# A fused projection trunk on one core: VectorE multiplies branch B's products by sigmoids from SBUF load buffers instead of a PSUM copy, and work moves inside units 30, 36, 40 and 41

## The chip, the cores and the metric

The kernel runs on one core of one Trainium2 chip. The metric is device microseconds (us) of one execution; three executions of the kernel before took 1065.69, 1066.88 and 1069.13 us, median 1066.88 us.

## What is computed

One layer of a hybrid convolution trunk on 1024 prompt rows plus 16 meta rows and 8 sample rows, all in float32, with 1024 channels. Cut to what matters here:

```
proj = rmsnorm(h) @ w_in                      # 1024 x 9216
a_val, a_glu, a_gate, b_h, b_c, b_b, b_gate, m_a, m_b = split(proj)
c_a = layernorm(dwconv31(a_val * sigmoid(a_glu)) + bias)
y_a = silu(c_a) * silu(a_gate)
y_b = b_b * dwconv3(b_c * b_h) * silu(b_gate)
merged = sigmoid(m_a) * (y_a @ w_pa) + sigmoid(m_b) * (y_b @ w_pb)
out = rmsnorm(h + merged @ w_out)
```

The change concerns `sigmoid(m_b) * (y_b @ w_pb)` ("branch B's products by sigmoids") and the layernorm and gate steps of `y_a`.

## The kernel before

The big products are done in **units**. A unit u (0 to 43, `UNITS`) makes two blocks of 128 output columns ("p" and "q") over all tokens, each token range cut into two halves, by a seven-product scheme of Strassen's kind: slots s = 0 to 6, each 24 matmuls on TensorE (PE) with fp32r operands, of which each operand is split into a high and a low part. Unit kinds: agate, glu, short and gate (u = 0 to 24), then mix and agate (u = 25 to 35, numbered n = 0 to 10 by `late(u)`), then pb (u = 36 to 39, index i = 0 to 3: `y_b @ w_pb`) and pa (u = 40 to 43: `y_a @ w_pa`). NZ = 36 and NPB = 40 are the first units of the last two phases, where the right operand changes: `load_quad`, `load_x22`, `x_sum`, `x_high` and `x_low` make the seven operand combinations of the new phase, and slot s of units 36 and 40 waits for `x_low(p, s)`.

Every engine runs its own list, written out by hand as one loop over u. Engines meet through semaphores alone, so an instruction that waits holds all that stands behind it on its engine.

- PE: slot s of unit u waits in `slot_waits`. Slot 0 waits for `c11` of unit u-1, slot 1 for `c12` of u-1, slot 2 for `first_product(u)`, slot 3 for the last results of u-1 (`freed`), slot 4 for `third_product(u)`, slot 5 for `fourth_product(u)`, slot 6 for `c22(u)`.
- ScalarE (ACT) copies products 0, 2 and 3 out of PSUM (`first_product` line 1121, `third_product` 1151, `fourth_product` 1166), rounds weights (`w_hi`, 998) and operands (`x_high`, 1014), applies the functions (`act_first` 1180, `act_late` 1195, `act_last` 1210) and the silu of the layernorm (`norm_swish`, 1272). In pb units it also runs `stage_sigmoids` (1189): it copies a row of sigmoids of 128x516 from a load buffer in SBUF (`sgb` or `sgb_late`, loaded in turn by `load_sgb(k)`, k = 3i + 0, 1, 2) into `sgc`, two parts of the PSUM tensor `spare`.
- VectorE (DVE) adds products in PSUM to them (`c11` 1684, `c22` 1690, `c12` 1695), multiplies in pb units by `sgc` (`after_c11` 1702, `after_c22` 1716, `after_c12` 1740) and by a row in `g3` (`after_c21` 1775), sums weight blocks (`weight_sum`, 1677, steps 0 to 3), makes operands (`x_sum` 1519, `x_low` 1482), and in late units runs `normalize_c` (1797, 1799) and `gate_c` (1805) over rows of 128x1032. In pa units `merge` (1707, 1709) multiplies by sigmoids and adds branch B.
- GpSimd (POOL) makes the low parts of weights (`w_lo`, 931): step n of unit u+1 after `w_hi` of it.
- SyncE (SP) issues loads and spills in a list of its own, each after its waits: `load_rb11` 454, `load_rb21` 462, `load_rb22` 479, `load_u13` 444, `load_sgb` 613, `load_sg2` 620, `spill_pb1` 624, `spill_pbq2` 628, `spill_pbq1` 632, `spill_pb2` 636, `load_quad` 591, `load_x22` 597, `load_siga` 645, `load_old` 658.

Three waits matter in the pb units. `load_rb21(u+2)` waits for the last weight sum of unit u+1, which DVE makes in unit u. `first_product`, `third_product` and `fourth_product` of a pb unit wait until the spills of the unit before have left `g3` and `g1`. And `load_sgb(k)` waits until its buffer is free:

```python
                else:
                    sp.wait_ge(sgc_ready, k - 1)
                src = (m_spill[:, 2 * m, 0:HY], m_spill[:, 2 * m + 1, HY:TOK], m_spill[:, 2 * m + 1, 0:HY])[n]
                sp.dma_start(sgbs[k % 2][:, :], src).then_inc(sgb_in[k % 2], 16)
```

## Time and profile before

| | before |
|---|---|
| runs shown, us | 1065.69, 1066.88, 1069.13 (median 1066.88) |
| profiled execution, us | 1073.57 |
| its span (first to last instruction), us | 1071.7 |
| mean granted TensorE clock | 0.991 |
| PE busy | 1029.4 us (96%) |
| DVE busy | 828.3 us (77%) |
| POOL busy | 512.9 us (48%) |
| ACT busy | 472.4 us (44%) |

Busy time is the time in which an engine worked, as a share of the span. A timeline row gives the start, the time that the row covers, the engine, the source line, the operation with its output and inputs, and in brackets how long the engine had been idle before it and which instruction ended that. A row "x3" joins three instructions. For SP the time of a row is that of issuing a DMA, not of the transfer.

### The profile page before, as it was taken

The numbers are of one execution on the slowest core, as the hardware profiler recorded it, in microseconds if no ns is written. First come the engines' busy times: TensorE is split into PE (matmuls) and PEld (weight loads), VectorE is DVE, ScalarE is ACT, GpSimd is POOL, SyncE is SP. The second block draws the span as 40 slices with busy tenths as digits, with TensorE's granted clock in tenths as the row PEclk, the third lists the DMA queues.
The fourth block names the chain that finished last, engine by engine and source line by source line (L and its number), as shares of the span: only waits on it lengthen the run. The fifth ranks groups of instructions, "written<-read, shape, count | busy, mean of one in ns | idle before, by whom it ended". The sixth has DMA issues, their size and how long they took to land. (4 is left out here: it accounts for less than half of the span.)

```text
span 1071.7 us, 19851 instructions
## 1 busy us (share of the span) xinstructions
PE 1029.4 (96%) x7948; PEld 1001.4 (93%) x7948; DVE 828.3 (77%) x906; ACT 472.4 (44%) x725; POOL 512.9 (48%) x369
## 2 busy tenths in 40 slices
PE   5898999999999999999999999899998999999997
PEld 5898999999999999999999999899998999998885
DVE  6779989899898989999896575875595398765533
ACT  7752443433444343344334556457463355232311
POOL 3155665656656565565664554345573445420000
PEclk9999999999999999999999999999999999999999
DMA  8675756666665675666557455574945836455321
GB/s 269 162 167 143 180 143 161 171 146 163 168 169 145 153 180 136 173 162 170 139 147 231 147 175 173 184 255 164 307 150 166 278 109 208 146 201 177 118 80 40
DMA packets 183535, 181.03 MB, mean 169 GB/s; under 512 B 9135, under 2 KB 145455, under 8 KB 182404
## 3 DMA queue, kind: packets, MB, share of 16 engines
q1 hardware_dynamic: 168468, 152.50, 44.2%
q0 software_dynamic: 14976, 27.27, 14.2%
q8 instruction: 63, 1.03, 0.4%
q14 instruction: 28, 0.23, 0.1%
HBM read 118.46 MB, written 35.00 MB: 143 GB/s over the span
## 5 line engine op out<-in xcount | busy, mean ns | idle before, releaser
L2040 PE MATMUL pp<-xop,wop 128*128 128x262 f32 (+1 forms) x7224 | 894.6, 286 | 23.2 <-DVE big L1690 7.1
L2040 PEld LDWEIGHTS pp<-xop,wop 128*128 128x128 f32 x7224 | 887.4, 190 | 28.3 <-issue 24.8
L931 POOL TENSOR_TENSOR wop<-ring,wop 128x512 fp32r<-128x512 f32 (+1 forms) x256 | 436.9, 1713 | 397.5 <-ACT wop L998 390.2
L998 ACT ACTIVATE wop<-ring 128x512 fp32r<-128x512 f32 (+1 forms) x262 | 181.6, 700 | 227.4 <-PE pp L2040 217.6
L1588 DVE SCALAR_TENSOR_TENSOR big<-big,cst 128x513 f32<-128x513 f32 x112 | 110.5, 987 | 0.8
L2200 PE MATMUL pp<-xop,wop 128*128 128x512 f32 x384 | 89.2, 394 | 0.0
L2200 PEld LDWEIGHTS pp<-xop,wop 128*128 128x128 f32 x384 | 72.0, 188 | 16.8
L1599 DVE SCALAR_TENSOR_TENSOR spare<-big,tap_sum,spare 128x512 f32<-128x512 f32 x112 | 83.8, 748 | 0.3
L1588 DVE SCALAR_TENSOR_TENSOR spare<-big,cst,spare 128x512 f32<-128x512 f32 x112 | 83.6, 747 | 0.0
L1690 DVE TENSOR_TENSOR big<-big,pp 128x524 f32<-128x524 f32 (+1 forms) x43 | 29.9, 696 | 52.8 <-PE pp L2040 50.6
L1677 DVE TENSOR_TENSOR ring<-ring 128x512 f32<-128x512 f32 x68 | 64.6, 990 | 0.2 <-DMA ring<-in_w_pb_dram 0.2
L1151 ACT ACTIVATE big<-pp 128x524 f32<-128x524 f32 (+1 forms) x43 | 26.1, 608 | 74.5 <-PE pp L2040 64.3
L1684 DVE TENSOR_TENSOR big<-pp,big 128x524 f32<-128x524 f32 (+1 forms) x43 | 30.0, 697 | 37.2 <-PE pp L2040 30.5
L1695 DVE TENSOR_TENSOR big<-pp,big 128x524 f32<-128x524 f32 (+1 forms) x43 | 30.0, 697 | 29.0 <-PE pp L2040 29.0
L1121 ACT ACTIVATE big<-pp 128x524 f32<-128x524 f32 (+1 forms) x43 | 26.1, 607 | 59.0 <-PE pp L2040 52.0
L1482 DVE TENSOR_TENSOR xop<-big,xop 128x2064 fp32r<-128x2064 f32 (+1 forms) x18 | 45.1, 2519 | 1.8 <-ACT xop L1014 1.8
L1166 ACT ACTIVATE big<-pp 128x524 f32<-128x524 f32 (+1 forms) x43 | 25.8, 599 | 37.4 <-PE pp L2040 37.4
L1014 ACT ACTIVATE xop<-big 128x2064 fp32r<-128x2064 f32 (+1 forms) x18 | 34.7, 1931 | 11.0 <-PE pp L2040 8.2
L1519 DVE TENSOR_TENSOR big<-big 128x2064 f32<-128x2064 f32 (+1 forms) x12 | 33.1, 2759 | 0.1
L910 POOL DMA_DIRECT2D ring<-ring x26 | 23.3, 897 | 16.1 <-DMA ring<-in_w_in_dram 16.1
L1309 ACT ACTIVATE y_stage<-y_stage 128x1024 f32<-128x1024 f32 (+1 forms) x9 | 9.6, 1062 | 45.7 <-DVE y_stage L1996 39.6
L915 POOL DMA_DIRECT2D ring<-ring x26 | 22.5, 867 | 14.8 <-DMA ring<-ring 6.9
(128 smaller groups left out, 715.9 us busy)
## 6 DMA issues: line engine op xcount, KB each, us to landing
ring<-in_w_in_dram SPq DMA_DIRECT2D x222, 256.0 KB, 3.4
ring<-ring POOLq DMA_DIRECT2D x104, 256.0 KB, 4.4
big<-c_spill SPq DMA_DIRECT2D x16, 516.0 KB, 5.2
big<-yb_spill SPq DMA_DIRECT2D x5, 1032.0 KB, 8.4
big<-ya_spill SPq DMA_DIRECT2D x5, 1032.0 KB, 9.4
m_spill<-big SPq DMA_DIRECT2D x16, 262.0 KB, 4.3
yb_spill<-big SPq DMA_DIRECT2D x8, 516.0 KB, 5.3
c_spill<-big SPq DMA_DIRECT2D x8, 516.0 KB, 4.5
```

The source lines that it names most:

```text
L931: G.tensor_tensor(wop[:, s0:s1, 1, :], raw, f(wop[:, s0:s1, 0, :]), ALU.subtract).then_inc(wlo, 1)
L998: A.activation(wop[:, s0:s1, 0, :], raw, ACT.Copy).then_inc(whi, 1)
L1014: A.activation(xview(p, s, 0), x_src(p, s), ACT.Copy).then_inc(xhi, 1)
L1482: V.tensor_tensor(xview(p, s, 1), x_src(p, s), f(xview(p, s, 0)), ALU.subtract).then_inc(xlo, 1)
L1519: V.tensor_tensor(out, x, y, op).then_inc(xsum, 1)
L1588: ins = V.scalar_tensor_tensor(out=out, in0=u(tap, n), scalar=const(j, tap), in1=out, op0=ALU.mult, op1=ALU.add)
L1599: ins = V.scalar_tensor_tensor(out=acc_s, in0=acc_u[:, i:i + HALF], scalar=tap_sum[:, j, i:i + 1], in1=acc_s if i else odd, op0=ALU.mult, ...
L1677: V.tensor_tensor(out, x, y, ALU.add).then_inc(usum, 1)
L1684: V.tensor_tensor(dst, psum_half(u, 1), dst, ALU.add).then_inc(ev, 1)
L1695: V.tensor_tensor(dst, psum_half(u, 5), dst, ALU.subtract).then_inc(ev, 1)
L2040: last = T.matmul(out, wop[:, s, wp, P * k:P * (k + 1)], xop[s][:, xp, k, n * ch:n * (ch + 1)], start=(s in FRESH and k == 0 and m == 0), ...
L2200: last = T.matmul(pp[(t + 2) % 3][:, h, :], tile_op(t, xp)[:, k, :], xop[2 * h + wp][:, k // KH, k % KH, 0:512], start=(k == 2 and m == 0) ...
```

## The change

1. `stage_sigmoids`, its twelve ACT copies and the PSUM tensor view `sgc` go. DVE's three multiplies of a pb unit read the sigmoids from `sgb` or `sgb_late` (SBUF) and wait themselves for the load (`sigmoids_in`).
2. A load buffer is now free only when DVE has multiplied. So `load_sgb(k)` waits for the multiply of k - 2, and the loads stand later in SP's list: k = 3i + 1 at the start of unit i (for i > 0), k = 3i + 2 behind `spill_pb1(i)`, k = 3i + 3 at the unit's end.
3. Unit 30 (n = 5): on DVE `c11` now stands before `normalize_c(1)`, and `c22` before `gate_c(0)` and `normalize_c(2)`; on ACT `norm_swish(0)` moves behind the weight roundings.
4. Units 36 and 40: two of the three weight sums for the next unit stand before `c22`, only the last behind it.
5. Unit 40: `load_old(0)` is issued before `load_rb21(42)`, not before `load_rb22(42)` (its data is used by the merges that stand in units 40 and 41).

```diff
-                    sp.wait_ge(sgc_ready, k - 1)
+                    sp.wait_ge(pb_step, 4 * ((k - 2) // 3) + (k - 2) % 3 + 1)
...
-                if kind == "pb":
-                    load_sgb(3 * i + 2)
+                if kind == "pb" and i:
+                    load_sgb(3 * i + 1)
...
+                if u == NPB:
+                    load_old(0)
                 if ahead:
                     load_rb21(u + 2)
...
-                if u == NPB:
-                    load_old(0)
-                if kind == "pb" and i < 3:
-                    load_sgb(3 * i + 3)
+                if kind == "pb":
+                    load_sgb(3 * i + 2)
...
                     if i < 3:
-                        load_sgb(3 * i + 4)
+                        load_sgb(3 * i + 3)
...
-            def stage_sigmoids(m, n):
-                k = 3 * m + n
-                act.wait_ge(sgb_in[k % 2], 16 * (k // 2 + 1))
...
-                A.activation(sgc, sgbs[k % 2][:, :].rearrange("p (c w) -> p c w", w=CY), ACT.Copy).then_inc(sgc_ready, 1)
...
-                if kind == "pb":
-                    stage_sigmoids(i, 1)
...
-                if n == 5:
-                    norm_swish(0)
...
                 if n == 5:
+                    norm_swish(0)
                     norm_swish(1)
                     norm_swish(2)
...
+            def sigmoids_in(k):
+                dve.wait_ge(sgb_in[k % 2], 16 * (k // 2 + 1))
+
+            def sigmoids(k):
+                return sgbs[k % 2][:, :].rearrange("p (c w) -> p c w", w=CY)
...
-                    dve.wait_ge(sgc_ready, 3 * i + 1)
-                    V.tensor_tensor(half(g3, u, 0), half(g3, u, 0), sgc, ALU.mult).then_inc(pb_step, 1)
+                    sigmoids_in(3 * i + 0)
+                    V.tensor_tensor(half(g3, u, 0), half(g3, u, 0), sigmoids(3 * i + 0), ALU.mult).then_inc(pb_step, 1)
...
-                if n == 5:
-                    normalize_c(1)
...
                 c11(u)
+                if n == 5:
+                    normalize_c(1)
...
-                if VSUM <= u + 1 < NU and u not in (NZ, NPB):
-                    for step in (1, 2, 3):
+                if VSUM <= u + 1 < NU:
+                    for step in (1, 2) if u in (NZ, NPB) else (1, 2, 3):
                         weight_sum(u + 1, step)
...
                 if u in (NZ, NPB):
-                    for step in (1, 2, 3):
-                        weight_sum(u + 1, step)
+                    weight_sum(u + 1, 3)
...
+                if n == 5:
+                    gate_c(0)
+                    normalize_c(2)
```

DVE's list around unit 30, before and then with the change (the change's lines stand 12 to 18 lower: `c11` is 1666, `c22` 1672, `weight_sum` 1659, `normalize_c` 1785 and 1787, `gate_c` 1793):

```order
L1677 TENSOR_TENSOR ring<-ring 128x512
L1797 TENSOR_TENSOR big<-big 128x1032
L1799 TENSOR_TENSOR big<-big 128x1032
L1684 TENSOR_TENSOR big<-pp,big 128x524
L1677 TENSOR_TENSOR ring<-ring 128x512 x3
L1805 TENSOR_TENSOR big<-big 128x1032
L1797 TENSOR_TENSOR big<-big 128x1032
L1799 TENSOR_TENSOR big<-big 128x1032
L1690 TENSOR_TENSOR big<-big,pp 128x524
```

```order
L1659 TENSOR_TENSOR ring<-ring 128x512
L1666 TENSOR_TENSOR big<-pp,big 128x524
L1785 TENSOR_TENSOR big<-big 128x1032
L1787 TENSOR_TENSOR big<-big 128x1032
L1659 TENSOR_TENSOR ring<-ring 128x512 x3
L1672 TENSOR_TENSOR big<-big,pp 128x524
L1793 TENSOR_TENSOR big<-big 128x1032
L1785 TENSOR_TENSOR big<-big 128x1032
L1787 TENSOR_TENSOR big<-big 128x1032
```

`c11` now has one row of the layernorm less ahead of it, and `c22` one gate and one row less; all four row operations now stand between `c22` and what follows it.

DVE's list in unit 36, from `x_low(1, 5)` to the last multiply, before and then with the change (1464 is now `x_low`, 1690, 1704 and 1728 the multiplies):

```order
L1482 TENSOR_TENSOR xop<-big,xop 128x4x516
L1702 TENSOR_TENSOR big<-big,spare 128x516
L1690 TENSOR_TENSOR big<-big,pp 128x516
L1482 TENSOR_TENSOR xop<-big,xop 128x4x516
L1716 TENSOR_TENSOR big<-big,spare 128x516
L1677 TENSOR_TENSOR ring<-ring 128x512 x3
L1695 TENSOR_TENSOR big<-pp,big 128x516
L1740 TENSOR_TENSOR big<-big,spare 128x516
```

```order
L1464 TENSOR_TENSOR xop<-big,xop 128x4x516
L1690 TENSOR_TENSOR big<-big,sgb 128x516
L1659 TENSOR_TENSOR ring<-ring 128x512 x2
L1672 TENSOR_TENSOR big<-big,pp 128x516
L1464 TENSOR_TENSOR xop<-big,xop 128x4x516
L1704 TENSOR_TENSOR big<-big,sgb_late 128x516
L1659 TENSOR_TENSOR ring<-ring 128x512
L1677 TENSOR_TENSOR big<-pp,big 128x516
L1728 TENSOR_TENSOR big<-big,sgb 128x516
```

Two weight sums now stand between `x_low(1, 5)` and `x_low(1, 6)`, and the multiplies name the load buffers.

SP's list in unit 37, from the load of sigmoids ahead of the first pair of `load_quad` to the one behind the second pair, before and then with the change (all lines 2 to 3 lower: 611 is `load_sgb`, 588 `load_quad`, 622 `spill_pb1`):

```order
L613 DMA sgb_late<-m_spill 128x516
L591 DMA big<-ya_spill 128x4x516 x2
L454 DMA ring<-in_w_pb_dram 128x4x128
L620 DMA big<-m_spill 128x516
L462 DMA ring<-in_w_pb_dram 128x4x128
L624 DMA mb_spill<-big 128x516
L591 DMA big<-ya_spill 128x4x516 x2
L613 DMA sgb<-m_spill 128x516
```

```order
L611 DMA sgb<-m_spill 128x516
L588 DMA big<-ya_spill 128x4x516 x2
L451 DMA ring<-in_w_pb_dram 128x4x128
L618 DMA big<-m_spill 128x516
L459 DMA ring<-in_w_pb_dram 128x4x128
L622 DMA mb_spill<-big 128x516
L588 DMA big<-ya_spill 128x4x516 x2
L611 DMA sgb_late<-m_spill 128x516
```

The places of the loads look alike, but what they load has moved by one: before, the load ahead of the first `load_quad` pair is k = 5 and the one behind the second pair k = 6; with the change they are k = 4 and k = 5.

## Rows read from the trace of the kernel before

**Rows 1.** First part of the page: busy time, share, instructions.
```profile
PE 1029.4 (96%) x7948; PEld 1001.4 (93%) x7948; DVE 828.3 (77%) x906; ACT 472.4 (44%) x725; POOL 512.9 (48%) x369
```
**Rows 2.** Timeline of PE: start us, us, instructions [idle before <-releaser].
```profile
676.36 3.15 PE L2040 MATMUL pp<-xop,wop 128*128 128x262 f32 x24 [1.06 <-ACT big L1166]
683.29 112.74 PE L2040 MATMUL pp<-xop,wop 128*128 128x262 f32 x912 [3.78 <-DVE big L1690]
797.10 8.92 PE L2040 MATMUL pp<-xop,wop 128*128 128x258 f32 x72 [1.07 <-ACT big L1121]
807.65 3.15 PE L2040 MATMUL pp<-xop,wop 128*128 128x258 f32 x24 [1.63 <-ACT big L1166]
811.77 14.73 PE L2040 MATMUL pp<-xop,wop 128*128 128x258 f32 x120 [0.97 <-issue]
828.13 14.73 PE L2040 MATMUL pp<-xop,wop 128*128 128x258 f32 x120 [1.62 <-ACT big L1151]
845.22 37.93 PE L2040 MATMUL pp<-xop,wop 128*128 128x258 f32 x312 [2.36 <-ACT big L1121]
...
888.09 24.15 PE L2040 MATMUL pp<-xop,wop 128*128 128x258 f32 x192 [1.64 <-ACT big L1121]
914.58 54.11 PE L2040 MATMUL pp<-xop,wop 128*128 128x258 f32 x432 [2.35 <-DVE big L1707]
```
**Rows 3.** Timeline of DVE in unit 30.
```profile
670.80 1.22 DVE L1797 TENSOR_TENSOR big<-big 128x1032 f32<-128x1032 f32 x1
...
673.21 0.70 DVE L1684 TENSOR_TENSOR big<-pp,big 128x524 f32<-128x524 f32 x1
...
676.91 2.33 DVE L1797 TENSOR_TENSOR big<-big 128x1032 f32<-128x1032 f32 x1
679.27 3.27 DVE L1799 TENSOR_TENSOR big<-big 128x1032 f32<-128x1032 f32 x1
682.46 0.69 DVE L1690 TENSOR_TENSOR big<-big,pp 128x524 f32<-128x524 f32 x1
```
**Rows 4.** Timeline of ACT in unit 30.
```profile
674.49 1.24 ACT L1272 ACTIVATE big<-big,cst 128x1032 f32<-128x1032 f32 x1
675.63 0.59 ACT L1166 ACTIVATE big<-pp 128x524 f32<-128x524 f32 x1
```
**Rows 5.** Timeline of DVE and POOL in unit 42, where both work in SBUF.
```profile
943.63 4.28 POOL L931 TENSOR_TENSOR wop<-ring,wop 128x1024 fp32r<-128x1024 f32 x2 [1.53 <-ACT wop L998]
943.98 2.78 DVE L1709 TENSOR_TENSOR big<-big 128x516 f32<-128x516 f32 x1
946.68 1.78 DVE L1707 TENSOR_TENSOR big<-big 128x516 f32<-128x516 f32 x1
```
**Rows 6.** DVE's groups by form: one of the multiplies that reads PSUM.
```profile
L1740 DVE TENSOR_TENSOR big<-big,spare 128x516 f32<-128x516 f32 x4 | 2.8, 692 | 2.4 <-ACT spare L1189 2.4
```
**Rows 7.** Timeline of SP in units 36 and 37.
```profile
814.15 0.38 SPq L462 DMA_DIRECT2D ring<-in_w_pb_dram  x1
...
833.13 2.38 SPq L613 DMA_DIRECT2D sgb<-m_spill  x1
```
**Rows 8.** Line 613, the loads of sigmoids: issue to landing.
```profile
DMA to landing us min/median/max: 2.8/5.6/10.8
```
**Rows 9.** Line 632, the spills that `third_product` waits for: issue to landing.
```profile
DMA to landing us min/median/max: 4.3/6.3/7.8
```
**Rows 10.** Timeline of ACT in units 37 and 38.
```profile
827.38 0.60 ACT L1151 ACTIVATE big<-pp 128x516 f32<-128x516 f32 x1 [5.93 <-DMA mb_spill<-big]
...
843.95 0.61 ACT L1189 ACTIVATE spare<-sgb 128x516 f32<-128x516 f32 x1 [6.16 <-DMA sgb<-m_spill]
```
**Rows 11.** Windows: stretch, its length, busy us by engine (x instructions), PE clock, DMA share, GB/s.
```profile
828.13:845.22 17.09, 14.73 (x121) 14.55 (x121) 4.11 (x7) 5.48 (x10) 6.66 (x4) 1.00 1.07 388
```
**Rows 12.** Timeline of DVE in units 40 and 41.
```profile
897.65 2.30 DVE L1482 TENSOR_TENSOR xop<-big,xop 128x2064 fp32r<-128x2064 f32 x1
...
907.35 0.97 DVE L1707 TENSOR_TENSOR big<-big 128x516 f32<-128x516 f32 x1 [4.98 <-issue]
```

More of the change, by code:

```diff
@@ L278, in decoder_step @@
         spare = [spare_pair[:, 0, :], spare_pair[:, 1, :]]
-        sgc = spare_pair[:, :, 0:CY]
         acc_b, acc_s = spare[0][:, 0:HALF], spare[1][:, 0:HALF]
@@ L311, in decoder_step @@
         ga_in, ys_step, ya_step, nswish = [sem("ga_in0"), sem("ga_in1")], sem("ys_step"), sem("ya_step"), sem("nswish")
-        sgc_ready = sem("sgc_ready")
         sgb_in = [sem("sgb_in0"), sem("sgb_in1")]
@@ L1180, in act_first @@
                     A.activation(src, src, ACT.Sigmoid if kind == "mix" else ACT.Silu).then_inc(late_step, 1)
-            def stage_sigmoids(m, n):
-                k = 3 * m + n
-                act.wait_ge(sgb_in[k % 2], 16 * (k // 2 + 1))
-                if n:
-                    act.wait_ge(pb_step, 4 * m + n)
-                else:
-                    wait(act, pb_step, 4 * m - 1)
-                A.activation(sgc, sgbs[k % 2][:, :].rearrange("p (c w) -> p c w", w=CY), ACT.Copy).then_inc(sgc_ready, 1)
             def act_late(u, h):
@@ L1421, in _ @@
                     square_row(3)
-                if kind == "pb":
-                    stage_sigmoids(i, 2)
                 if n >= 0:
@@ L1442, in _ @@
                     std_row(2)
-                if more and UNITS[v][0] == "pb":
-                    stage_sigmoids(UNITS[v][1], 0)
             merged_late(0)
@@ L1714, in after_c22 @@
                     dve.wait_ge(ev, snap_at(u, 1))
-                    dve.wait_ge(sgc_ready, 3 * i + 2)
-                    V.tensor_tensor(half(g1, u, 1), half(g1, u, 1), sgc, ALU.mult).then_inc(pb_step, 1)
+                    sigmoids_in(3 * i + 1)
+                    V.tensor_tensor(half(g1, u, 1), half(g1, u, 1), sigmoids(3 * i + 1), ALU.mult).then_inc(pb_step, 1)
                 if kind == "pa" and i:
@@ L1738, in after_c12 @@
                     dve.wait_ge(ev, snap_at(u, 2))
-                    dve.wait_ge(sgc_ready, 3 * i + 3)
-                    V.tensor_tensor(half(g1, u, 0), half(g1, u, 0), sgc, ALU.mult).then_inc(pb_step, 1)
+                    sigmoids_in(3 * i + 2)
+                    V.tensor_tensor(half(g1, u, 0), half(g1, u, 0), sigmoids(3 * i + 2), ALU.mult).then_inc(pb_step, 1)
                 if kind == "pa":
@@ L1899, in _ @@
                     add_square(7)
-                if n == 5:
-                    gate_c(0)
-                    normalize_c(2)
                 if n == 6:
```

## The prediction

> **What bounds the kernel now.** I read the page's busy line first: PE works 96% of the span and no other engine more than 77% [rows 1]. So work taken off ACT or DVE is worth nothing by itself; only what PE stands still for can be won. The second view is therefore PE's timeline, where the brackets are its stalls and the releaser says who was late. The stalls between 660 and 968 us are in [rows 2]: unit 30 (1.06 and 3.78 us), unit 36 (1.07, 1.63, 0.97), unit 37 (1.62), unit 38 (2.36), and units 40 and 41 (1.64, 2.35). Their sum is 16.5 us, and that is the most that this change could give. A slot of PE lasts 2.95 us (five slots, x120, in 14.73 us [rows 2]), which is the unit of time below. The third view is the timelines of DVE, ACT and SP ahead of each stall.
>
> One more fact decides much of what follows. Where a VectorE operation with both inputs in SBUF meets a POOL operation, one of them stands still: in unit 42 a 128x516 add takes 2.78 us and the multiply after it 1.78 us [rows 5], while a multiply with one input in PSUM takes 0.69 us in every pb unit [rows 6]. The two excesses, 2.1 and 1.1 us, are what one POOL product of 128x1024 and one of 128x512 cost DVE. The start times show that whoever waits goes first when the other ends, so the two alternate.
>
> **The change part by part.**
>
> *The twelve copies go.* Each is 0.6 us of ACT [rows 10]; ACT is busy 44% [rows 1], so only those count that stood ahead of a late `first_product` or `fourth_product`; they are priced below, stall by stall. The twelve multiplies now have both inputs in SBUF. Unhindered I take 0.69 us as before [rows 6]; against POOL each can take up to 2.78 [rows 5]. In units 37 to 39 the weight sums behind them already pay that wait and DVE idles several slots per unit, so there I take nothing.
> The Trainium skill, "SBUF — State Buffer", section "SBUF: two separate sides", says that VectorE and GpSimd share a port pair as an exclusive lock for a whole instruction, and that a VectorE operation counts if it has two SBUF inputs; this speaks against the change, which makes twelve such operations out of twelve that did not count. Rows 5 agree with the whole-instruction part. If all twelve met a small product, the rule would add an estimated 13 us of DVE time.
>
> *Unit 30.* `c11` ran at 673.21 and now takes the place where the first row operation stood, 670.80: 2.4 us earlier [rows 3]. `act_first` and with it `fourth_product` (675.63) come 2.4 us earlier, and `norm_swish(0)`, 1.24 us, is no longer ahead of it [rows 4]. PE's stall of 1.06 goes. `c22` at 682.46 stood behind a gate and two row operations that POOL stretched to 2.33 and 3.27 us [rows 3]; it now follows the weight sums at about 676 us, before PE needs it. The stall of 3.78 goes. The displaced work is late next. With T the end of slot 4: ACT rounds weights and makes `norm_swish(0)` by T + 2.4; DVE's `gate_c(0)` then meets POOL's wide product (2.1 us, bounds 0 and 2.1) and ends at about T + 5.7, `normalize_c(2)` (two of 1.22 unhindered [rows 3]) at T + 8.2, `c12` at T + 8.9. PE wants `c12` for slot 1 of unit 31 at T + 8.85: 0.1 us lost at most. Behind `norm_swish(2)`, which ends at T + 9.45, stand six ACT operations of 0.6 us, the last of them `first_product(31)`: T + 13.1, wanted at T + 11.8. So 1.3 us come back (0 to 2.6), and unit 30 gives 4.84 - 1.3 = **3.5 us**.
>
> *Units 36 to 38, stalls of 7.65 us.* Unit 36: without the copies slot 2 starts 0.5 us earlier and `fourth_product` no longer waits for DVE's multiply, but slot 6 still needs `x_low(1, 6)`. Ahead of that now stand two weight sums (0.7 each) and, since their results let ACT and POOL start at once, one POOL product (1.1). I get slot 6 at about 811.2, against 811.77 [rows 2]: 0.5 us won. Unit 37: the last weight sum now stands behind a multiply and two POOL products (2.1 and 1.1), so `load_rb21(38)`, issued at 814.15 right after it [rows 7], goes at about 815.7. Behind it in SP's list stands the load of k = 2, which before stood ahead of this unit's weight loads: issue 816.9, landing 2.8 to 5.6 later [rows 8], multiply done at about 821.5, spill landing 5.8 later (4.3 to 7.8 [rows 9]), `third_product` 0.6: slot 4 at 828, against 828.13 [rows 2], where ACT also waited for that spill [rows 10]. Same stall, another route. Unit 38: ACT no longer waits 6.16 us for a load of sigmoids [rows 10], so `first_product` is in time and 2.36 us of stall go. But the load of k = 5 now stands behind both `load_quad` pairs, where the load at 833.13 stood [rows 7], in a stretch in which the DMA share is 1.07 and 388 GB/s move [rows 11]. That load took 10.8 us [rows 8, 10]. So DVE's last multiply of unit 37 waits until about 844, its spill leaves at 845 and lands 4.3 to 6.3 later [rows 9]: `third_product(38)` at 850 to 851 and slot 4 of unit 38 at about 851, against 851.1 before (845.22 plus two slots [rows 2]). The stall moves from slot 2 to slot 4. Sum for units 36 to 38: **0.3 us** won (1.3 lost to 4 won).
>
> *Units 40 and 41, stalls of 4.0 us.* ACT loses a copy ahead of `first_product(40)`: 0.5 us earlier. DVE's multiply in the tail of unit 39 waits for one POOL product (1.1), which pushes the chain of `x_low` that slots 3 to 6 of unit 40 follow closely. Two weight sums (1.4) and part of a product then stand ahead of `x_low(2, 6)`, which began at 897.65 and took 2.30 [rows 12]: 897.65 + 1.1 + 1.4 + 0.4 + 2.3 = 902.9, so slot 6 comes 2.9 us later. In return DVE no longer idles 4.98 us for `load_old(0)` [rows 12]: the load is issued some 8 us earlier, lands before it is wanted even at the longest time of [rows 8], and the seven merge operations end at about 913.5. Slot 3 of unit 41 starts at 902.9 + 4 x 2.95 = 914.7, against 914.58 [rows 2]: **nothing** (1.8 won to 2.5 lost). What bounds it is now the `x_low` chain, not the merges.
>
> Sum: 3.5 + 0.3 + 0 = 3.8 us, so 1073.57 - 3.8 = 1069.8 for an execution like the profiled one. That one lies 6.7 us above the median of the runs shown (1066.88); I take the difference from the median: 1063.1 us.
>
> **The rivals.**
> *More goes than I say* (0.22). If the loads of k = 2 and k = 5 land in time, the stalls of units 37 and 38 go too (1.6 and 2.4), unit 36 keeps only its 0.5, and units 40 and 41 give their best, 1.8: 3.5 + 0.5 + 1.6 + 2.4 + 1.8 = 9.8 us, 1057.1 us. For it: sigmoid loads also landed in 2.8 us [rows 8]. Against it: the full queues [rows 11].
> *The gain of unit 30 comes back* (0.16). ACT's row of six small operations is late by 2.6 us instead of 1.3, and units 36 to 38 lose 1.3 and 40 to 41 0.5: 2.2 - 1.8 = 0.4 us, 1066.5 us. For it: POOL's wide product is due just then.
> *Slower* (0.12). The waits for sigmoids sit on DVE, and behind them stands `c21`, which frees PE's banks for slot 3. If the load of k = 5 lands 2 us later than the slowest of [rows 8] and its spill takes the 7.8 of [rows 9], slot 4 of unit 38 starts 4 us later than before; with 1.3 lost in unit 37, 2.5 in 40 and 41 and unit 30 at 2.2 this is 5.6 us lost, 1072.5 us. It decides from a landing at about 847 us in the time of the old trace.
> The lock rule cited above bears on this rival, since more collisions delay the last weight sum and so every load behind it.
> That the change does not do what it says I hold excluded: the lists show the copies gone and the moves made.
>
> **How the numbers follow.** My forecast (0.50) has a range of its own, 1061.0 to 1065.5, from the bounds of unit 30. About 0.3% (3.2 us) is what a measurement can tell from no change, so faster means below 1063.7. Of the forecast's 0.50 some 0.31 lie below it, with the first rival 0.53. Of the third rival 0.10 lie above 1070.1. The rest, 0.37, is no change. The range reaches from the first rival's 1057.0 to 1068.5, which leaves out most of the slower case and a little below.
>
> **What would show it.** Unit 30: no stall behind `c22`, and one of about 1.3 us at slot 2 of unit 31, released by `first_product`. Unit 38: a stall at slot 4 released by `third_product`, and DVE waiting some 9 us for `sgb_late` before its last multiply of unit 37. Unit 40: a stall of 2 us or more ahead of slot 6, released by `x_low`, and none at slot 3 of unit 41. I am wrong if units 37 and 38 run without stalls, or if a stall above 2 us stays in units 30 and 31.

## The result, and the profile of the changed kernel

The changed kernel takes 1059.64 us (median of five executions, 1059.01 to 1061.98), the kernel before on the same chip 1066.92 us (five, 1065.69 to 1069.53). The ratio is 0.9932 with a 95% interval of 0.9911 to 0.9953: 7.3 us less, against 3.8 us forecast. The direction was right and the time lies inside the range, but the forecast size was about half of what came, and the time is 1.4 us below the narrower range that the forecast itself had (1061.0 to 1065.5).

| | before | changed |
|---|---|---|
| profiled execution, us | 1073.57 | 1061.83 |
| its span, us | 1071.7 | 1060.0 |
| mean granted TensorE clock | 0.991 | 0.997 |

The first part of the page of the changed kernel, which answers to [rows 1]:

```profile
PE 1024.5 (97%) x7948; PEld 996.1 (94%) x7948; DVE 830.9 (78%) x906; ACT 465.8 (44%) x713; POOL 520.7 (49%) x369
```

ACT has lost 6.6 us and twelve instructions, POOL has 7.8 us more of busy time for the same 369 instructions; PE bounds the kernel as before. So I go to the stalls of PE, which answer to [rows 2] (timeline of PE; the bracket holds the stall and who ended it, and "issue" means that the profile shows no releaser):

```profile
682.50 6.08 PE L2027 MATMUL pp<-xop,wop 128*128 128x262 f32 x48 [0.23 <-ACT big L1119]
691.14 96.64 PE L2027 MATMUL pp<-xop,wop 128*128 128x262 f32 x792 [2.56 <-ACT big L1149]
788.33 8.92 PE L2027 MATMUL pp<-xop,wop 128*128 128x258 f32 x72 [0.55 <-ACT big L1119]
797.55 3.12 PE L2027 MATMUL pp<-xop,wop 128*128 128x258 f32 x24 [0.30 <-issue]
802.97 12.03 PE L2027 MATMUL pp<-xop,wop 128*128 128x258 f32 x96 [2.30 <-issue]
816.15 20.52 PE L2027 MATMUL pp<-xop,wop 128*128 128x258 f32 x168 [1.16 <-DVE big L1763]
837.19 34.96 PE L2027 MATMUL pp<-xop,wop 128*128 128x258 f32 x288 [0.52 <-DVE big L1763]
873.04 3.12 PE L2027 MATMUL pp<-xop,wop 128*128 128x258 f32 x24 [0.89 <-DVE big L1677]
877.27 8.93 PE L2027 MATMUL pp<-xop,wop 128*128 128x258 f32 x72 [1.10 <-ACT big L1119]
887.28 3.12 PE L2027 MATMUL pp<-xop,wop 128*128 128x258 f32 x24 [1.08 <-issue]
892.09 26.33 PE L2027 MATMUL pp<-xop,wop 128*128 128x258 f32 x216 [1.69 <-issue]
919.06 37.91 PE L2027 MATMUL pp<-xop,wop 128*128 128x258 f32 x312 [0.64 <-DVE big L1677]
```

A slot is 24 matmuls, so the counts tell the places: slots 2 and 4 of unit 31; slots 2, 5 and 6 of unit 36; slot 3 of units 37 and 38; slots 1, 2, 5 and 6 of unit 40; slot 1 of unit 42. Set against [rows 2] (and one stall of 0.18 us at unit 40 that stands between them):

| stretch | stalls before, us | changed, us | difference | the sum said |
|---|---|---|---|---|
| units 30, 31 | 4.84 | 2.79 | -2.05 | -3.5 |
| units 36 to 38 | 7.65 | 4.83 | -2.82 | -0.3 |
| units 40 to 42 | 4.17 | 5.40 | +1.23 | 0 |
| sum | 16.66 | 13.02 | -3.64 | -3.8 |

The sum of the stalls is what I forecast, out of terms that were each wrong. The rest of the gain is in another view. A row of windows gives the stretch, its length, the busy time of PE, of its weight loads, DVE, ACT and POOL (with counts), then the granted clock, the DMA share and GB/s. The windows of the kernel before show the granted clock behind two of its stalls, 3.78 us ending at 683.29 and 2.35 us ending at 914.58:

```profile
680.00:684.00 4.00, 0.71 (x4) 0.74 (x5) 4.00 (x4) 1.43 (x2) 1.44 (x1) 0.93 0.48 165
684.00:688.00 4.00, 4.00 (x24) 4.00 (x24) 3.96 (x3) 1.41 (x3) 1.62 (x1) 0.64 0.18 51
688.00:692.00 4.00, 4.00 (x35) 4.00 (x34) 1.00 (x2) 2.15 (x4) 1.28 (x1) 1.00 0.96 281
...
912.00:916.00 4.00, 1.65 (x12) 1.47 (x12) 3.93 (x6) 0.60 (x1) 0.54 (x1) 0.95 0.01 4
916.00:920.00 4.00, 4.00 (x24) 4.00 (x23) 2.18 (x4) 0.68 (x2) 0.00 (x0) 0.63 0.94 307
```

PE is busy all of 684 to 688 us and does 24 matmuls there, against 35 in the four microseconds behind. The clock is at its lower level (1.2 GHz) for part of these windows: 4 x (0.07 + 0.36) = 1.7 us are lost behind the first stall and 4 x (0.05 + 0.37) = 1.7 behind the second. Busy time hides this, since PE counts as busy at either level. Below, "half clock" means such a stretch. In the profile of the changed kernel no window of 4 us between 56 us and the last matmul is below 1.00; behind its longest stall (2.56 us) it reads so:

```profile
688.00:692.00 4.00, 1.44 (x12) 1.26 (x12) 3.97 (x5) 1.61 (x4) 0.00 (x0) 1.00 1.04 400
692.00:696.00 4.00, 4.00 (x36) 4.00 (x35) 1.09 (x2) 1.85 (x4) 1.46 (x2) 1.00 0.92 267
```

Behind 576 us the two traces therefore differ by 3.64 us of stalls and twice 1.7 us lost at half clock, 7.0 us together. The two spans differ by 11.7: the other 4.7 us lie ahead of 576 us, where the profiled execution of the kernel before had a stall of 3.35 us in unit 2 and lost 1.7 us at half clock behind it. The change does not touch that place, and it is most of why that execution stood so far above the median.

### The profile page after: what moved, and what is told of

Same layout as the page of the kernel before. It is cut to its first block, busy times and chain, and to the rows that moved or that the text cites. A ratio compares the mean times of both kernels' runs of the same rounds, so it can differ in the third digit from the quotient of the medians.

```text
span 1060.0 us, 19828 instructions
## 1 busy us (share of the span) xinstructions
PE 1024.5 (97%) x7948; PEld 996.1 (94%) x7948; DVE 830.9 (78%) x906; ACT 465.8 (44%) x713; POOL 520.7 (49%) x369
## 4 chain that ended last, share of the span: by engine, by line
PE 82%; DVE 8%; DMA 3%; issue 3%; ACT 2%; SPq 1%; POOL 0%; DVEq 0%; ACTq 0%
PE pp L2027 72%; PE pp L2187 8%; DVE xop L1464 1%; DVE ring L1659 1%; DMA sgb_late<-m_spill 1%; PE pp L2044 1%; DMA big<-mb_spill 1%; PE spare L2203 1%; DVE big L1501 1%; ACT wop L1028 1%; DVE x_stage L1453 1%; DMA ga_spill<-big 1%; DVE big L1695 1%; DMA x_stage<-in_x_prompt_dram 1%; DVE big L1697 1%
## 5 line engine op out<-in xcount | busy, mean ns | idle before, releaser
L929 POOL TENSOR_TENSOR wop<-ring,wop 128x512 fp32r<-128x512 f32 (+1 forms) x256 | 444.2, 1742 | 379.2 <-ACT wop L996 375.0
L1570 DVE SCALAR_TENSOR_TENSOR big<-big,cst 128x513 f32<-128x513 f32 x112 | 105.8, 945 | 0.8
L1659 DVE TENSOR_TENSOR ring<-ring 128x512 f32<-128x512 f32 x68 | 67.4, 1029 | 0.0
L1298 ACT ACTIVATE y_stage<-y_stage 128x1024 f32<-128x1024 f32 (+1 forms) x9 | 9.5, 1060 | 45.7 <-DVE y_stage L1983 39.7
```

Of the source, the lines that this page charges most:

```text
L929: G.tensor_tensor(wop[:, s0:s1, 1, :], raw, f(wop[:, s0:s1, 0, :]), ALU.subtract).then_inc(wlo, 1)
L1570: ins = V.scalar_tensor_tensor(out=out, in0=u(tap, n), scalar=const(j, tap), in1=out, op0=ALU.mult, op1=ALU.add)
L1659: V.tensor_tensor(out, x, y, ALU.add).then_inc(usum, 1)
```

## The experiments

Theory A: the gain is stalls taken away, plus a second price that a long stall can carry, a stretch at half the granted clock behind it. Theory B: a stall costs its own length; the clock has nothing to do with these stalls, and the gain beyond 3.8 us is somewhere else (the parts help one another, or the last moves earn it). The stalls given below are those behind 576 us in the one profiled execution of each kernel; line numbers shift by a few between kernels. The kernels were compared on several chips, on which the kernel before took 1066.92 to 1069.21 us, so the ratio counts more than the time.

### Parts of the change alone

**only_u30**: the kernel before with item 3 alone (shown are DVE's moves; ACT's `norm_swish(0)` moves too).

```diff
-                if n == 5:
-                    normalize_c(1)
...
                 c11(u)
+                if n == 5:
+                    normalize_c(1)
...
-                if n == 5:
-                    gate_c(0)
-                    normalize_c(2)
...
+                if n == 5:
+                    gate_c(0)
+                    normalize_c(2)
```

> The kernel before with the moves of unit 30 alone. Theory A (a stall of PE costs its length, and a long one also a stretch at half the TensorE clock): the stalls of 1.06 and 3.78 us give way to one of about 2.6 us at slot 4 of unit 31, released by third_product, 2.3 us saved, and the stretch at half clock behind the stall of 3.78, worth 1.6 us, goes too: 1062.5 to 1063.5 us. Theory B (stalls alone, as the prediction summed them): 1064 to 1065 us. If the 2.6 us stall is not there, 2 us less in both.

Measured: 1064.46 us (1063.22 to 1066.87), ratio 0.9956 (0.9942 to 0.9969), 4.7 us. Both stalls of unit 30 are gone, one of 2.25 stands at slot 4 of unit 31 as in the changed kernel, and half clock follows it and the 2.34 at unit 41. So the half clock of unit 30 moved with the stall; theory A had said that it would go. The time as it stands lies in theory B's range. But here the kernel before took 1068.41 us; the ratio put on 1066.92 us gives 1062.2 (1060.7 to 1063.6), which takes in theory A's range and not B's. So the time speaks for A, while the trace does not show the reason that A gave.

**mult_only**: the kernel before with items 1 and 2 alone (ACT's copies go, the loads wait for DVE's multiplies; shown is one of the three multiplies).

```diff
-                    dve.wait_ge(sgc_ready, 3 * i + 1)
-                    V.tensor_tensor(half(g3, u, 0), half(g3, u, 0), sgc, ALU.mult).then_inc(pb_step, 1)
+                    sigmoids_in(3 * i + 0)
+                    V.tensor_tensor(half(g3, u, 0), half(g3, u, 0), sigmoids(3 * i + 0), ALU.mult).then_inc(pb_step, 1)
```

> The kernel before with the multiplies from the load buffers and the moved loads of sigmoids alone. Theory A: units 36 to 38 lose some 2 us of stall (the one of 2.36 us in unit 38 shrinks below 1), units 40 and 41 keep 1.64 and 2.35 us and the stretch at half clock behind the latter: 1064 to 1066 us. Rival (multiplies with two SBUF inputs collide with POOL and the later loads hold DVE): 1067 to 1069 us.

Measured: 1063.78 us (1062.31 to 1065.56), ratio 0.9952 (0.9939 to 0.9964), 5.1 us. This part, which my sum gave 0.3 us, is worth as much as unit 30: the stalls of units 36 to 38 fall from 7.65 to 3.0 us. The 3.77 us in unit 30 are still followed by half clock; the 2.35 us at unit 41 are there as before, and nothing follows them. The rival's 1067 to 1069 us did not come. In units 40 to 42, which items 1 and 2 were not aimed at, the stalls rise from 4.17 to 6.08 us; slot 1 of unit 40 waits 0.88 (0.18 before), and those of 1.08 at slot 5 of unit 40 and 0.66 at slot 1 of unit 42 are new (timeline of PE):

```profile
874.27 3.12 PE L2029 MATMUL pp<-xop,wop 128*128 128x258 f32 x24 [0.88 <-DVE big L1678]
...
888.50 14.99 PE L2029 MATMUL pp<-xop,wop 128*128 128x258 f32 x120 [1.08 <-issue]
...
921.15 38.21 PE L2029 MATMUL pp<-xop,wop 128*128 128x258 f32 x312 [0.66 <-DVE big L1678]
```

**copies_u30**: items 1 to 3 together, without the weight sums (4) and the old rows (5).

```diff
-                if u == NPB:
-                    load_old(0)
                 if ahead:
                     load_rb21(u + 2)
...
+                if u == NPB:
+                    load_old(0)
...
-                if VSUM <= u + 1 < NU:
-                    for step in (1, 2) if u in (NZ, NPB) else (1, 2, 3):
+                if VSUM <= u + 1 < NU and u not in (NZ, NPB):
+                    for step in (1, 2, 3):
```

> The change without its items 4 and 5: the three weight sums of units 36 and 40 stay behind c22, and the old rows are loaded where they were before; what is left is the multiplies from the load buffers (items 1 and 2) and unit 30 (item 3). Each of these two alone had 0.995 to 0.996. Theory A (stalls and stretches at half clock add up, and what two parts save in different units is saved by both): 0.9908 to 0.992, so items 4 and 5 together give nothing or cost 1 to 2 us; the stall in front of slot 3 of unit 41 is back at 2 to 2.4 us, with VectorE waiting some 5 us for the old rows, while slot 6 of units 36 and 40 starts earlier. Rival (items 4 and 5 earn part of the gain): 0.9945 or more, with the stall at slot 3 of unit 41 followed by a stretch at half the granted clock.

Measured: 1060.26 us (1059.37 to 1064.75), ratio 0.9923 (0.9903 to 0.9943), 8.2 us. The two parts add up, within the intervals, and items 4 and 5 together give nothing that can be measured. The trace has the stall back that item 5 was to remove (timeline of PE, slot 3 of unit 41), and that of slot 6 of unit 36 shrinks from 2.30 to 0.28:

```profile
801.44 14.74 PE L2028 MATMUL pp<-xop,wop 128*128 128x258 f32 x120 [0.28 <-issue]
...
902.18 14.65 PE L2028 MATMUL pp<-xop,wop 128*128 128x258 f32 x120 [2.35 <-DVE big L1695]
```

### Parts taken out of the change

**late_sums**: the change with item 4 undone.

```diff
-                if VSUM <= u + 1 < NU:
-                    for step in (1, 2) if u in (NZ, NPB) else (1, 2, 3):
+                if VSUM <= u + 1 < NU and u not in (NZ, NPB):
+                    for step in (1, 2, 3):
...
-                    weight_sum(u + 1, 3)
+                    for step in (1, 2, 3):
+                        weight_sum(u + 1, step)
```

> The change with the three weight sums of units 36 and 40 put back behind c22. Theory A (the early sums only move stalls, from the merges of unit 41 to x_low in units 36 and 40): slot 6 of units 36 and 40 starts 1 to 2 us earlier, slot 3 of unit 41 waits instead, 1059 to 1061 us. Rival (the early sums are worth their place, since POOL and the loads behind it start earlier): 1062 us or more.

Measured: 1059.69 us (1058.20 to 1061.05), ratio 0.9913 (0.9899 to 0.9927), stalls of 10.13 us. The rival (1062 us or more) did not come. By the trace item 4 costs 2.9 us of stalls against the first trace of the change, but 0.5 us against its second (after_again, below); the ratios overlap. So item 4 can't be told from nothing.

**old_late**: the change with item 5 undone (the move of `load_old(0)` in the diff of copies_u30).

> The change with the first load of branch B's rows for unit 40 put back behind the second weight load. Theory A (this load, not the merges' own length, made the stall of 2.35 us at slot 3 of unit 41): DVE idles 4 to 7 us again before the merges, slot 3 of unit 41 waits 2 to 4 us and a stretch at half clock may follow: 1061.5 to 1065 us. Rival (unit 40's chain of x_low now ends so late that the load is hidden in either place): 1059 to 1060.5 us.

Measured: 1065.67 us (1064.92 to 1070.25, twelve executions), ratio 0.9978 (0.9966 to 0.9989): only 2.4 us under the kernel before. The rival (1059 to 1060.5) is out; the time is above theory A's range, the ratio put on 1066.92 us (1064.6) inside it. With item 4 in place DVE reaches the merges late, and then waits for the old rows on top of it, as before (DVE's timeline, unit 40):

```profile
900.55 0.70 DVE L1695 TENSOR_TENSOR big<-big 128x516 f32<-128x516 f32 x1 [5.14 <-issue]
```

Units 40 and 41 now have 8.15 us of stalls, against 5.42 in copies_u30 and 4.76 in the change. Slot 3 of unit 41 waits again, behind the 1.66 us at slot 6 of unit 40 that come with item 4:

```profile
907.50 52.57 PE L2027 MATMUL pp<-xop,wop 128*128 128x258 f32 x432 [2.35 <-DVE big L1695]
```

So item 5 earns its place only because item 4 is there. The profiled execution was the fastest of the twelve, so its trace (14.70 us of stalls, no half clock) shows the lower end of what this version loses.

### Stalls made on purpose

In the changed kernel unit 34 runs without a stall and at full clock. These two add VectorE fills ahead of its `c22`, each waiting for the one before; nothing reads what they write. stall_long has ten, stall_short seven:

```diff
+                if n == 9:
+                    dve.wait_ge(prod, prod_at(u, 4))
+                    for i_held in range(10):
+                        V.memset(spare[0][:, :], 0.0).then_inc(held, 1)
+                        dve.wait_ge(held, i_held + 1)
```

> The same with ten fills: a stall of about 4.2 us in front of slot 6 of unit 34. Theory A: 4.2 us and a further 1.6 us of a stretch at half the granted clock right behind it, 5.8 us over the change: ratio 0.998 to 0.999, and windows of 4 us behind the stall show a granted clock of 0.5 to 0.7. Theory B: 4.2 us over the change, ratio 0.997, granted clock 1.0 behind the stall.

> The change, with seven extra VectorE fills put ahead of c22 of unit 34, where the trace of the changed kernel shows no stall at all; they begin when slot 4 of the unit has been multiplied, and should make TensorE wait about 2.3 us in front of slot 6. They compute nothing that is used. Theory A (a stall costs its own length, and a long one costs a second time, by a stretch at half the granted clock behind it, as it stands behind the stalls of 3.4 to 3.8 us in every trace and behind some of those of 2.3): ratio to the kernel before of 0.994 to 0.997, that is 2.3 us over the change, or 3.9 with the stretch at half clock, which the profile may or may not show. Theory B (a stall costs its length and nothing else, the dips of the clock belong to something else): ratio 0.995, no dip behind unit 34.

**stall_long**: 1068.04 us (1065.08 to 1069.95), ratio 0.9993 (0.9980 to 1.0006). The stall came out at 4.64 us (first fence, PE), and the windows behind it (second fence) show the clock fall:

```profile
762.27 27.99 PE L2033 MATMUL pp<-xop,wop 128*128 128x262 f32 x216 [4.64 <-DVE big L1673]
```

```profile
762.00:766.00 4.00, 3.73 (x19) 3.76 (x20) 4.00 (x5) 1.26 (x2) 0.00 (x0) 0.61 0.60 191
766.00:770.00 4.00, 4.00 (x34) 4.00 (x33) 1.77 (x1) 1.25 (x3) 1.29 (x1) 0.97 0.38 109
```

Half clock costs 4 x (0.39 + 0.03) = 1.7 us, where the changed kernel ran at full clock: the stall put in brought it. The ratio lies 0.0061 and 0.0067 above the two measurements of the change, 6.5 to 7.2 us, where stall and half clock make 6.3 and the stall alone 4.6. Theory B's ratio of 0.997 is outside the interval; but it was reckoned from the change's own ratio, which is uncertain by 0.002 (0.9911 to 0.9953), so the time alone does not exclude 4.6 us. What speaks against B is the clock behind the stall, where it expected 1.0.

**stall_short**: 1063.53 us (1063.23 to 1066.26), ratio 0.9954 (0.9939 to 0.9969), 2.4 to 3.0 us over the change. The stall was 2.64 us, ending at 759.18, and half clock followed even this one (windows of stall_short):

```profile
759.00:761.00 2.00, 1.82 (x12) 1.85 (x13) 2.00 (x3) 1.26 (x2) 0.00 (x0) 0.82 0.98 350
761.00:763.00 2.00, 2.00 (x11) 2.00 (x10) 2.00 (x3) 0.00 (x0) 0.00 (x0) 0.50 1.07 348
763.00:765.00 2.00, 2.00 (x16) 2.00 (x15) 1.68 (x1) 1.11 (x2) 0.00 (x0) 0.83 0.36 126
```

The time, with 2.6 us to be expected by B and 4.3 by A, lies nearer to B, and the mean clock of the timed executions is that of the change (0.9952, table below). So this run shows the half clock in its trace and not in its time.

### The changed kernel again, and repairs

**after_again**: the changed kernel, unaltered, for comparison on the chip of the next three.

> The changed kernel as it is, on the chip of the next three: 1059 to 1062 us, no stretch at half clock behind unit 1, and stalls of about 13 us in all from unit 30 on. If the time of the kernel with late sums (1059.69 us on another occasion) is matched within 0.5 us, the early sums are worth nothing; theory A of that run, now with the traces in hand, expects the change to be 1.5 to 2.5 us slower than it.

Measured: 1060.16 us (1058.34 to 1063.31), ratio 0.9926 (0.9909 to 0.9942). Its trace has 10.65 us of stalls, 2.4 fewer than the first one (unit 37's is absent), and one stretch of half clock, behind the 2.27 us of slot 6 of unit 36, which none followed in the first trace. So one trace of a kernel is good to some 2 us on either count. Against late_sums the change is 0.5 us slower by the medians and 1.4 by the ratios: the 1.5 to 2.5 us of theory A are not shown.

**sgb2_early**: the load of k = 2 goes ahead of the loads for unit 38.

```diff
                 if kind == "pb":
                     load_sg2(i)
+                if u == NZ:
+                    load_sgb(2)
...
-                if kind == "pb":
+                if kind == "pb" and i:
                     load_sgb(3 * i + 2)
```

> The change with the load of sigmoids k = 2 issued in unit 36 ahead of load_rb21(38). Theory A (the load's place behind the wait for the last weight sum holds DVE 5.7 us and so slot 3 of unit 37): DVE no longer idles there, the stall of 1.16 us goes, and the spill that third_product(37) waits for leaves 5 us earlier: 1.0 to 1.5 us less than the change. Rival (the burst of operand loads behind it only starts earlier and the load of k = 5 lands as late as before, relative to PE): the stall comes back in unit 38, 0 to 0.4 us less.

Measured: 1059.39 us (1058.73 to 1061.38), ratio 0.9919 (0.9906 to 0.9932). DVE's wait of 5.66 us and the stalls of units 37 and 38 are gone from the trace; 0.8 us less in the medians, which can't be told from nothing.

**late_swish2**: late_sums, with `norm_swish(2)` of unit 30 moved behind a weight rounding of unit 31.

```diff
                     norm_swish(1)
-                    norm_swish(2)
...
                     w_hi(v, 5)
+                if n == 5:
+                    norm_swish(2)
```

> The change with late weight sums and with norm_swish(2) of unit 30 moved on ACT behind the last weight rounding. Theory A (norm_swish(2) holds w_hi(31, 4), so POOL, so the weight load and the spill queued behind it on SP, so third_product(31)): the stall of 1.3 to 2.6 us at slot 4 of unit 31 goes, 1.3 to 2.5 us less than with late sums alone, 1057.5 to 1058.5 us. Rival (the transfers of that moment are slow in any place): less than 0.5 us.

Measured: 1057.96 us (1057.23 to 1062.26), ratio 0.9908 (0.9891 to 0.9924). The stall of unit 31 becomes 0.51 and 0.17. It is the fastest median of the study, 2.2 us under the change on the same chip, with intervals that overlap. Against late_sums (ratio 0.9913) the move is worth 0.9 us of stalls in the traces (unit 31: 1.53 to 0.68) and 0.5 us by the ratios, less than the 1.3 to 2.5 expected.

**late_swish2_sgb2**: both repairs.

> Both: late weight sums, norm_swish(2) moved, and the load of k = 2 early. With late sums the last multiply of unit 36 waits for its spill behind the weight load that POOL releases, so theory A expects the early load to take only part of the 1.46 us stall at slot 4 of unit 37: 0.3 to 1.2 us less than the kernel before it. Rival (the spill's place in SP's list decides alone): 0 us.

Measured: 1058.81 us (1057.46 to 1058.87), ratio 0.9908 (0.9893 to 0.9922). With the weight sums back, the early load gained nothing: a stall of 1.89 us stands at unit 37, released by `third_product`.

**best1**: the change with both repairs (item 4 kept), and the second pair of `load_quad` one unit later.

```diff
-                if u == NZ + 1:
+                if u == NZ + 2:
                     load_quad(2, 0)
                     load_quad(2, 1)
```

> The change with three further moves: the second normalisation half of swish goes behind the first sigmoid piece of unit 31 (takes away the wait ahead of slot 4 of unit 31), the third sigmoid load of unit 37 goes ahead of the load of unit 38's branch (takes away VectorE's wait of 5.66 us), and the second pair of quadrant loads goes one unit later (keeps that burst away from the load of unit 38's late sigmoids). Theory A: of the 13.0 us of stalls behind unit 30, about 2.0 (unit 31), 1.2 (unit 37) and 0.5 (unit 38) go: 1056 to 1058, ratio 0.989 to 0.991. Rival: the stalls move on by a slot or two, as they did where the weight sums were moved back: 1058.5 to 1060, ratio 0.992.

Measured: 1060.49 us (1060.00 to 1062.55), ratio 0.9922 (0.9908 to 0.9935): the rival was right. The stalls aimed at went, but a new one of 2.74 us stands at slot 1 of unit 40, and half clock costs 5.1 us in this trace, more than in any other.

### All of them in one account

Every result lists each execution's mean granted clock, so the half clock of the timed executions can be had without their traces. For each kernel: the stalls of its trace less those of the kernel before (16.66 us); its mean clock less that of 56 executions of the kernel before (0.9935), times 1060 us; the sum; and what the ratio says, with its interval, times the median of the kernel before beside it.

| kernel | stalls, us | by stalls | mean clock | by clock | sum | measured |
|---|---|---|---|---|---|---|
| the change | 13.02 | -3.6 | 0.9952 | -1.8 | -5.5 | -7.3 (-9.5 to -5.0) |
| after_again | 10.65 | -6.0 | 0.9957 | -2.3 | -8.3 | -7.9 (-9.7 to -6.2) |
| only_u30 | 15.10 | -1.6 | 0.9960 | -2.7 | -4.2 | -4.7 (-6.2 to -3.3) |
| mult_only | 13.91 | -2.8 | 0.9947 | -1.3 | -4.0 | -5.1 (-6.5 to -3.8) |
| copies_u30 | 10.47 | -6.2 | 0.9952 | -1.8 | -8.0 | -8.2 (-10.4 to -6.1) |
| late_sums | 10.13 | -6.5 | 0.9960 | -2.7 | -9.2 | -9.3 (-10.8 to -7.8) |
| old_late | 14.70 | -2.0 | 0.9946 | -1.2 | -3.1 | -2.4 (-3.6 to -1.2) |
| sgb2_early | 9.66 | -7.0 | 0.9952 | -1.8 | -8.8 | -8.7 (-10.0 to -7.3) |
| late_swish2 | 8.22 | -8.4 | 0.9955 | -2.2 | -10.6 | -9.8 (-11.6 to -8.1) |
| late_swish2_sgb2 | 8.75 | -7.9 | 0.9962 | -2.9 | -10.8 | -9.8 (-11.4 to -8.3) |
| stall_short | 13.57 | -3.1 | 0.9952 | -1.8 | -4.9 | -4.9 (-6.5 to -3.3) |
| stall_long | 15.57 | -1.1 | 0.9929 | +0.6 | -0.5 | -0.8 (-2.1 to +0.6) |
| best1 | 10.00 | -6.7 | 0.9950 | -1.6 | -8.3 | -8.3 (-9.8 to -6.9) |

All thirteen sums lie inside the measured interval; by stalls alone nine of them do not. For the change itself it means -3.6 to -6.0 us by stalls, in its two traces, and -1.8 to -2.3 us by clock.

The table fits theory A, but it does not prove the size of the clock's part. Twelve of the thirteen clock terms lie between -1.2 and -2.9 us. A single shift of 2 us, such as an error in the one trace of the kernel before (16.66 us) would give, does nearly as well: it leaves only old_late and stall_long outside. And the single executions say that lost clock cost less than its length. Among the 56 of the kernel before, each compared within its own chip, those with 1 us more of lost clock (1 less the mean clock, times 1060 us) were 0.63 us longer (standard error 0.08); among the 87 of the thirteen kernels, each compared within its own kernel, 0.39 us (0.07). The mean clock also counts what was lost in the first 56 us (0 to 3.4 us in the traces) and behind the last matmul, which the change does not touch. At half a microsecond per microsecond ten of the thirteen sums lie inside. So the -1.8 to -2.3 us are rather an upper bound. That a long stall can bring half clock behind it is shown by the windows of stall_long and stall_short; how much of the 7.3 us that makes in the mean stays open: about 1 us at half the price, 1.8 to 2.3 us at the full one.

## Why the prediction was right in direction and short in size

**Unit 30 (3.5 us said, 2.05 in the trace).** That both stalls of unit 30 would go was right: `c22` ran at 670.87 us and PE did not wait for it. But a stall above 2 us stood in unit 31, which the prediction had named as a sign that it was wrong. The residue was at another place. I had 1.3 us at slot 2 of unit 31, behind `first_product`; it was 0.23. The 2.56 us at slot 4, behind `third_product`, I did not have. The step that failed was "the displaced work is late next": I followed ACT's row of six small operations to the one that PE waits for, but not to the one that POOL and SP wait for. The chain of waits ahead of 691 us shows it (ACT, POOL, SP, then ACT again, timelines of the changed kernel):

```profile
678.02 1.25 ACT L1261 ACTIVATE big<-big,cst 128x1032 f32<-128x1032 f32 x1 [4.01 <-DVE big L1787]
679.18 0.61 ACT L996 ACTIVATE wop<-ring 128x512 fp32r<-128x512 f32 x1
...
679.87 7.81 POOL L929 TENSOR_TENSOR wop<-ring,wop 128x512 fp32r<-128x512 f32 x4 [5.38 <-ACT wop L996]
...
682.06 0.38 SPq L476 DMA_DIRECT2D ring<-in_w_in_dram  x1
...
690.39 0.61 ACT L1149 ACTIVATE big<-pp 128x524 f32<-128x524 f32 x1 [5.45 <-DMA ga_spill<-big]
```

`norm_swish(2)` holds a weight rounding, that holds POOL, POOL's product holds `load_rb22(32)` on SP, and behind that in SP's list stands the spill that `third_product(31)` waits for. In late_swish2, late_swish2_sgb2 and best1, which move the first link, the stall at slot 4 is gone; so this is shown.

**Units 36 to 38 (0.3 us said, 2.82 in the trace).** The waits of DVE came as forecast. I said some 9 us for `sgb_late` before the last multiply of unit 37; it was 9.81. The other wait I had seen too, for k = 2. DVE, then SP's spill of line 630, then ACT:

```profile
813.63 1.77 DVE L1728 TENSOR_TENSOR big<-big,sgb 128x516 f32<-128x516 f32 x1 [5.66 <-DMA sgb<-m_spill]
...
835.64 0.80 DVE L1728 TENSOR_TENSOR big<-big,sgb_late 128x516 f32<-128x516 f32 x1 [9.81 <-DMA sgb_late<-m_spill]
...
836.47 0.32 SPq L630 DMA_DIRECT2D mb_spill<-big  x1
...
839.02 0.60 ACT L1149 ACTIVATE big<-pp 128x516 f32<-128x516 f32 x1 [4.49 <-DMA mb_spill<-big]
```

What failed is the next term, the spill behind the multiply. I took 4.3 to 6.3 us from [rows 9]. This one was issued at 836.47, and ACT went on at 839.02: 2.5 us. By then, the windows show, the burst of `load_quad` had ended: the DMA share falls from 1.08 to 0.30. The load of sigmoids that stood in the burst took 9.4 us, the longest of its line (611).

```profile
834.00:836.00 2.00, 2.00 (x19) 2.00 (x18) 0.36 (x1) 0.54 (x1) 1.28 (x1) 1.00 1.08 379
836.00:837.00 1.00, 0.67 (x6) 0.46 (x4) 1.00 (x3) 0.00 (x0) 0.00 (x0) 1.00 0.30 96
```

All four spills of that line (630), in the changed kernel:

```profile
DMA to landing us min/median/max: 2.0/3.6/6.0
```

So `third_product(38)` was in time, and slot 3 of unit 38 waited 0.52 us for `c21` in its place: of unit 38's 2.36 us, 1.84 went where I had all of it move to another slot. Unit 37 gave 0.46 (1.62 to 1.16), also with `c21` for `third_product`: its spill was issued at 815.43 and ACT went on at 817.50, 2.1 us later, where I had taken 5.8. So the same kind of spill lands sooner or later with what else the queues carry, as far as these rows tell, and I had put a landing from one state into another. Unit 36 came as forecast: 0.5 us won was said, and its three stalls fall from 3.67 to 3.15 us, with a larger one ahead of slot 6 (2.30 against 0.97), since `x_low(1, 6)` stands behind the weight sums; where item 4 was left out that one is 0.28.

**Units 40 and 41 (0 said, 1.23 lost in the trace).** The stall at slot 3 of unit 41 went and one stands ahead of slot 6 of unit 40, as listed; it is 1.69 us and not 2 or more, because 1.08 us stand already at slot 5. copies_u30 shows that items 4 and 5 are worth nothing together, which was the forecast, and old_late that item 4 loses without item 5. The loss comes with items 1 and 2: mult_only has the stalls at slots 1 and 5 of unit 40 and at slot 1 of unit 42 too; in only_u30 slot 1 of unit 40 waits 0.18 as before, and the other two are not there. DVE's last two multiplies of unit 39 took 0.39 and 0.78 us longer than the 0.69 of [rows 6]:

```profile
864.45 1.08 DVE L1704 TENSOR_TENSOR big<-big,sgb 128x516 f32<-128x516 f32 x1
...
872.93 1.47 DVE L1728 TENSOR_TENSOR big<-big,sgb_late 128x516 f32<-128x516 f32 x1
```

Between 846.81 and 886 us DVE's timeline has no idle time that could take this up. I had priced such a delay (1.1 us) and followed it through `x_low` to slot 6, not to `c12` of unit 39, which slot 1 of unit 40 waited for (0.89 us).

**The lock of VectorE and GpSimd.** The multiplies from the load buffers did meet POOL. DVE's groups by form for the second of them (count, then sum in us and mean in ns):

```profile
L1704 DVE TENSOR_TENSOR big<-big,sgb_late 128x516 f32<-128x516 f32 x2 | 3.6, 1788 | 0.0
L1704 DVE TENSOR_TENSOR big<-big,sgb 128x516 f32<-128x516 f32 x2 | 1.8, 886 | 0.1
```

Over the six such groups the twelve take 13.4 us, against 12 x 0.69 = 8.3 us before [rows 6]: 5.1 us more of DVE, 3.3 of it in the last two multiplies of unit 36 (2.88 and 1.77 us). The Trainium skill, "SBUF — State Buffer", section "SBUF: two separate sides", speaks against the change by its rule of an exclusive lock, which I weighed at up to an estimated 13 us. The trace agrees that the price exists. In units 37 and 38 DVE idles behind the multiplies, so little of it reached PE there; in unit 39 it does not.

**The term that was not in the sum: the clock.** I counted a stall at its length. The table ahead of the prediction gives a mean clock of 0.991, and I never asked where the missing part lay. The windows had two stretches that lost 1.7 us each, behind stalls that I said would go or change. "The most that this change could give", 16.5 us, left this price out, so the step that failed here is that a stall costs its length. With the two stretches the sum would be 3.8 + 3.4 = 7.2 us, 1059.7 us. That it meets the measured time so well is partly luck, since the timed executions give the clock no more than 1.8 to 2.3 us in the mean. That the sum of the stalls itself came out right (3.64) is luck between terms: 1.5 us too much in unit 30, 2.5 too little in units 36 to 38, 1.2 too much in units 40 and 41.

**The rivals.** The first (9.8 us) had the right idea for units 37 and 38: the stalls shrank because data landed sooner, though the spill and not the sigmoids. The gain of unit 30 did come back in part, by another route than the second rival's. The third fell with the landing time of the spill.

## What to carry to other kernels

Before a sum of stalls is made, read the granted clock in windows of a few microseconds behind each of the long ones: in these traces a stall that was followed by half clock cost PE about 1.7 us of work beyond its length, and one that is only shortened may keep or lose that price. Expect less in the mean of many executions, since half clock follows some of these stalls and not others. When work is displaced on an engine, follow every instruction that stands behind it to whoever waits for it, helpers and queues included, not only the one the bound engine waits for. And take a landing time from a row with the same queue state: the same kind of spill landed in 2.0 to 6.0 us here and 4.3 to 7.8 before.

## What the runs showed of the hardware that I had not expected

A stretch of half clock that stood by itself cost the same in every trace: the windows lose 1.68 to 1.72 us. The length of the stall ahead tells in part when one comes. In the fourteen traces (behind 60 us) all seven stalls of 2.64 us and longer are followed by one (2.64, 2.74, 3.35 twice, 3.77, 3.78, 4.64 us). Of the 22 stalls between 1.9 and 2.6 us eight are, and the same stall goes either way: that of slot 6 of unit 36, 2.27 to 2.31 us long in seven traces, is followed in three of them, that of 2.34 or 2.35 us at slot 3 of unit 41 in two of five. No stall shorter than 1.9 us was followed. The change's own two traces differ so: 2.30 us at slot 6 of unit 36 was not followed, 2.27 was. The Trainium skill, "TensorE: Matmul & The Clock Gate", in its Part 1 on the clock gate, says that the gate has two states, 1.2 and 2.4 GHz, and that the moment of the change at the start of matmul work varies from run to run. The traces agree with the two states, and here the fall varies as well. What decides for one stall of 2.3 us and not for the next one I did not try to find out, and it stays open.
